# A hybrid decoder layer on one core: another pace for two cache streams, other places for the compressed sums, and the gate stage's first rows in halves

## The diff under test

Three things are changed. In stage 2 eight of the sixteen gathers of the compressed cache stay in the first part, now at tiles 5, 6 and 7 (2, 3 and 3); the other eight go to POOL's queue in the second part, behind the copies of the queries of tile 1 (two of them) and of each later tile (one each), into two buffers `late_ring` that lie where the first part's work buffers were. In stage 3 the pages of keys go at an even pace of 64 over 72 units from unit 0 and the values likewise from unit 22; `zA` and `aA` are doubled, `Csuf` shares the buffer of `labA`, and the log and weight units move to 18, 36, 54, 72 and 20, 38, 56, 74. And the first part of the rows comes in two DMAs of four blocks k each, with a cast and a subtraction for each, while POOL's first gather waits for both.

```diff
+        ring_at = acur[0]
...
+        NCA = 8
+        late_ring = [arena[:, ring_at + 2048 * n:ring_at + 2048 * n + 2048] for n in range(2)]
+        cmp_buf = lambda g: cring[g % 3] if g < NCA else late_ring[g % 2]
+        cmp_in = [sem(f"cmp_in{n}") for n in range(5)]
...
             def cmp_gather(g):
-                if g >= 3:
-                    pool.wait_ge(S2["cmp_half"], 5 * (g - 2))
+                if 3 <= g < NCA or g >= NCA + 2:
+                    pool.wait_ge(S2["cmp_half"], 5 * (g - (2 if g < NCA else 1)))
...
-            CMP_AT = (0, 0, 2, 2, 3, 3, 3, 3)
+            CMP_AT = (0, 0, 0, 0, 0, 2, 3, 3)
...
                         last = G.tensor_copy(QBbd[t % 2][r, a, hh, :], TT[r, 4 + a, cols])
                 last.then_inc(S2["bdB"], 1)
+                if t:
+                    pool.wait_ge(S2["bdB"], t + 1)
+                    if t == 1:
+                        pool.wait_ge(S2["av_done"], len(units))
+                        pool.wait_ge(S2["R_ready"], len(units))
+                    for g in range(NCA + t if t > 1 else NCA, NCA + t + 1):
+                        cmp_gather(g)
+                        cmp_sum(g)
...
-        zA, labA, Csuf, aA = (flatT[:, 6144 + 256 * n:6400 + 256 * n] for n in range(4))
+        zAs = [flatT[:, 6144 + 256 * n:6400 + 256 * n] for n in range(2)]
+        aAs = [flatT[:, 6656 + 256 * n:6912 + 256 * n] for n in range(2)]
...
+        labA = tmp(256)
+        Csuf = labA
+        PARTS = ((0, 0, 4), (0, 4, 8), (1, 0, 8), (2, 0, 8))
...
-        K_SPAN = ((0, 15), (18, 38), (42, 62), (66, 80))
-        V_SPAN = ((18, 37), (42, 61), (66, 79), (84, 91))
-        LOGS, WEIGHTS = (15, 38, 62, 80), (17, 41, 65, 83)
...
+        FIRST_V = 22
+        LOGS, WEIGHTS = (18, 36, 54, 72), (20, 38, 56, 74)
+        k_unit = lambda g: g * 72 // 64
+        v_unit = lambda g: FIRST_V + g * 72 // 64
...
-            for c in range(3):
+            for n, (c, k0, k1) in enumerate(PARTS):
                 cols = slice(c * TC, min(c * TC + TC, SEQ))
-                sy.dma_start(hT[:, :, cols], hT_d[:, :, cols]).then_inc(hT_in[c], 16)
+                sy.dma_start(hT[:, k0:k1, cols], hT_d[:, k0:k1, cols]).then_inc(hT_in[n], 16)
...
-                if w in (9, 17):
-                    queries(2 + (w == 17))
+                if w in (8, 14):
+                    queries(2 + (w == 14))
...
-            order = [(at_unit(K_SPAN, max(g - 3, 0)), 0, g) for g in range(64)] + [(at_unit(V_SPAN, max(g - 3, 0)), 1, g) for g in range(64)]
+            pool.wait_ge(hT_in[1], 16)
+            order = [(k_unit(g - 3), 0, g) for g in range(64)] + [(v_unit(g - 3), 1, g) for g in range(64)]
...
                 if u < 3:
-                    pe.wait_ge(xlow_ready, c + 1)
+                    pe.wait_ge(xlow_ready, 1 if c == 0 else c + 2)
...
                 for k in range(KD):
+                    if u == 0 and k == 4:
+                        pe.wait_ge(xlow_ready, 2)
...
                 if u in LOGS:
                     i = LOGS.index(u)
                     act.wait_ge(z_ready, i + 1)
+                    if i:
+                        act.wait_ge(suf_ready, i)
+                        act.wait_ge(X_done, i)
...
-                    if i:
-                        act.wait_ge(vA_used, 16 * i)
+                    if i >= 2:
+                        act.wait_ge(vA_used, 16 * (i - 1))
...
-                    if i:
-                        dve.wait_ge(aA_ready, i)
+                    if i >= 2:
+                        dve.wait_ge(aA_ready, i - 1)
```

More of the change, by code:

```diff
@@ L1812, in build @@
         mtmp = tmp(TC)
-        hT_in = [sem(f"hT_in{c}") for c in range(3)]
+        labA = tmp(256)
+        Csuf = labA
+        PARTS = ((0, 0, 4), (0, 4, 8), (1, 0, 8), (2, 0, 8))
+        hT_in = [sem(f"hT_in{c}") for c in range(4)]
         gate_in = [sem(f"gate_in{n}") for n in range(2)]
@@ L1827, in build @@
         NU = 96
[L1828 to L1839 removed]
+        FIRST_V = 22
+        LOGS, WEIGHTS = (18, 36, 54, 72), (20, 38, 56, 74)
+        k_unit = lambda g: g * 72 // 64
+        v_unit = lambda g: FIRST_V + g * 72 // 64
+        keys_at = {u: [g for g in range(64) if k_unit(g) == u] for u in range(NU)}
+        values_at = {u: [g for g in range(64) if v_unit(g) == u] for u in range(NU)}
+        column_at = {u: [b for b in range(NB) if v_unit(8 * b + 7) + 1 == u] for u in range(NU)}
         block = stage3.enter_context(nc.Block())
@@ L1980, in _ @@
             weights_high(0)
-            for c in range(3):
-                act.wait_ge(hT_in[c], 16 if c < 2 else 17)
+            for n, (c, k0, k1) in enumerate(PARTS):
+                act.wait_ge(hT_in[n], 16 if c < 2 else 17)
                 cols = slice(c * TC, c * TC + TC)
-                nc.scalar.copy(hTh[:, :, cols], hT[:, :, cols]).then_inc(xhigh_ready, 1)
+                nc.scalar.copy(hTh[:, k0:k1, cols], hT[:, k0:k1, cols]).then_inc(xhigh_ready, 1)
             for u in range(NU):
@@ L1997, in _ @@
                     act.wait_ge(z_ready, i + 1)
+                    if i:
+                        act.wait_ge(suf_ready, i)
+                        act.wait_ge(X_done, i)
                     nc.scalar.preload_act_table_set("natural_log_exp_and_others")
-                    chain(A(labA, zA, ACT.Abs))
+                    chain(A(labA, zAs[i % 2], ACT.Abs))
                     chain(A(labA, labA, ACT.Exp, scale=-1.0))
@@ L2042, in suffix @@
                 dve.wait_ge(lab_ready, i + 1)
-                chain(V.scalar_tensor_tensor(labA, zA, 0.0, labA, ALU.max, ALU.add))
+                z = zAs[i % 2]
+                chain(V.scalar_tensor_tensor(labA, z, 0.0, labA, ALU.max, ALU.add))
                 chain(V.tensor_tensor_scan(Csuf[:, ::-1], restart3[:, ::-1], labA[:, ::-1], 0.0, ALU.mult, ALU.add))
-                V.tensor_tensor(zA, zA, Csuf, ALU.subtract).then_inc(suf_ready, 1)
+                V.tensor_tensor(z, z, Csuf, ALU.subtract).then_inc(suf_ready, 1)
             def weights(i):
@@ L2058, in _ @@
             weights_low(0)
-            for c in range(3):
+            for n, (c, k0, k1) in enumerate(PARTS):
                 cols = slice(c * TC, c * TC + TC)
-                dve.wait_ge(xhigh_ready, c + 1)
-                V.tensor_tensor(hTl[:, :, cols], hT[:, :, cols], f32(hTh[:, :, cols]), ALU.subtract).then_inc(xlow_ready, 1)
-            dve.wait_ge(xlow_ready, 3)
+                dve.wait_ge(xhigh_ready, n + 1)
+                V.tensor_tensor(hTl[:, k0:k1, cols], hT[:, k0:k1, cols], f32(hTh[:, k0:k1, cols]), ALU.subtract).then_inc(xlow_ready, 1)
+            dve.wait_ge(xlow_ready, 4)
             later = 0
```

25 lines of the change are left out of this document (13 added, 12 removed).

## The computation

```
# branch A: stick-breaking attention, 4 heads x 64; past = strictly earlier rows
z = q . k / 8
after = reverse cumsum of log_sigmoid(-z), without the row itself
o_a = sum over k of exp(log_sigmoid(z) + after) * v
# branch B, its compressed part: the mean of every 64 cached rows (+ pe), times phi
kcmp = rmsnorm(mean64(cache_nsa_cmp_k[page_table]) @ phi_k);  vcmp likewise
# merge of the four branches A, B, C, M
x += w_out( sum_i sigmoid(h @ w_gate_i) * (branch_i @ w_branch_i) )
# then a mixture of experts on the result
```

## The kernel as it stood

| | |
|---|---|
| median of three runs | 2519.17 us (2505.08 to 2520.36) |
| profiled execution | 2508.7 us, span 2506.7 us |
| mean granted TensorE clock | 0.879 of full speed |
| PE busy | 2087.8 us, 83% of the span |
| DVE, ACT, POOL busy | 860.8, 531.9, 444.3 us |
| DMA | 301.24 MB, mean 120 GB/s |
| stage 2 in the span | about 639 to 1081 us |
| stage 3 in the span | about 1258 to 1855 us |

### Profiler output for the unedited kernel

One profiled execution on the slowest core, in us unless ns is written; L12 is line 12 of the kernel. 1 busy time (PEld: TensorE's weight loads), 2 busy tenths in 40 slices (PEclk: granted clock), 3 DMA queues, 4 the chain that ended last, 5 costly groups with the idle time before them and its releaser, 6 DMA issues. The chain is left out here.

```text
span 2506.7 us, 26092 instructions
## 1 busy us (share of the span) xinstructions
PE 2087.8 (83%) x9964; PEld 1497.1 (60%) x9964; DVE 860.8 (34%) x1418; ACT 531.9 (21%) x1125; POOL 444.3 (18%) x548
## 2 busy tenths in 40 slices
PE   1779899995767888879859899998979967999992
PEld 0225545553644567679658688877754436777771
DVE  0032332332233456545256455555211141111113
ACT  1102222222044545422022112121201000111110
POOL 0000000000156600010011221322200004333323
PEclk8879999997588979965879899999989978999996
DMA  6000010000132100054264554645521108999315
GB/s 270 14 22 23 29 38 25 23 15 13 50 118 101 51 1 1 1 196 139 70 190 135 162 191 147 203 131 192 156 94 68 50 10 366 390 361 365 126 42 227
DMA packets 136801, 301.24 MB, mean 120 GB/s; under 512 B 28364, under 2 KB 87429, under 8 KB 122181
## 3 DMA queue, kind: packets, MB, share of 16 engines
q0 software_dynamic: 43840, 197.23, 21.4%
q1 hardware_dynamic: 92870, 102.75, 12.7%
HBM read 294.77 MB, written 36.61 MB: 132 GB/s over the span
## 5 line engine op out<-in xcount | busy, mean ns | idle before, releaser
L784 PE MATMUL PS<-arena,OT 128*128 128x492 f32 (+1 forms) x720 | 335.3, 618 | 10.2 <-ACT small L490 7.5
L1944 PE MATMUL PS<-rows_high,gate_high 128*128 128x344 f32 x768 | 265.8, 346 | 21.1 <-DVE rows_low L2062 21.1
L1945 PE MATMUL PS<-rows_low,gate_high 128*128 128x344 f32 x768 | 249.5, 325 | 0.0
L1946 PE MATMUL PS<-rows_high,gate_low 128*128 128x344 f32 x768 | 249.3, 325 | 0.0
L784 PEld LDWEIGHTS PS<-arena,OT 128*128 128x128 f32 (+1 forms) x720 | 134.2, 192 | 177.1 <-issue 160.1
L1944 PEld LDWEIGHTS PS<-rows_high,gate_high 128*128 128x128 f32 x768 | 148.5, 193 | 46.2 <-issue 41.8
L1945 PEld LDWEIGHTS PS<-rows_low,gate_high 128*128 128x128 f32 x768 | 148.4, 193 | 3.5
L1946 PEld LDWEIGHTS PS<-rows_high,gate_low 128*128 128x128 f32 x768 | 148.2, 193 | 0.0
L2194 PE MATMUL PS<-TT,small 128*128 128x512 f32 (+1 forms) x288 | 136.8, 637 | 10.9 <-DMA TT<-in_w_out 10.9
L1888 POOL DMA_INDIRECT TT<-in_cache_sb_k,page_rows x64 | 62.6, 978 | 378.4 <-DVE TT L2034 343.3
L1950 PE MATMUL PS<-OT,small 128*128 128x344 f32 x384 | 126.5, 452 | 0.0
(11 more groups left out here) (491 smaller groups left out, 3352.3 us busy)
## 6 DMA issues: line engine op xcount, KB each, us to landing
gate<-in_w_in SPq DMA_DIRECT2D x32, 512.0 KB
slot_rows<-small SPq DMA_DIRECT2D x32, 512.0 KB, 3.7
arena<-in_w_in SPq DMA_DIRECT2D x1, 9840.0 KB
OT<-in_x_prompt SPq DMA_DIRECT2D x8, 512.0 KB
hT_scratch<-OT SPq DMA_DIRECT2D x8, 512.0 KB
small<-in_w_branch SPq DMA_DIRECT2D x32, 128.0 KB
arena_last<-in_x_prompt SPq DMA_DIRECT2D x8, 512.0 KB
normed_rows<-arena_last SPq DMA_DIRECT2D x8, 512.0 KB, 2.6
```

Of the source, the lines that this page charges most:

```text
L784: last = MM(bank(PBANK[c])[0:R, 0:CH], hTs[:, j, 0:R], W1[:, j, c * CH:(c + 1) * CH], start=(j == 0), stop=(j == KD - 1))
L1944: MM(G, H[:, k, :], hTh[:, k, cols], start=(k == 0), stop=False)
L1945: MM(G, H[:, k, :], hTl[:, k, cols], start=False, stop=False)
L1946: MM(G, L[:, k, :], hTh[:, k, cols], start=False, stop=(k == KD - 1))
```

## Forecast, written ahead of the run

PE, 83% busy, was taken to lose time idling and then running at half clock. Terms -50 + 12 - 4 - 23.5 = -65.5 took 2508.7 to 2443; 5 added for the median gave 2448 us, range 2415 to 2482.

## Measured

Run time went down by 2.6%.

The changed kernel takes **2448.15 us** (median of four, 2445.42 to 2449.80) against 2514.49 us before (four, 2505.08 to 2520.36): ratio **0.9739, 95% interval 0.9702 to 0.9775**. The forecast was 2448, range 2415 to 2482. The median agrees better than the terms do; the table shows which of them missed. The profiled execution took 2449.8 us, span 2447.8, mean granted clock 0.882 (0.879 before).

The account below looks back on a forecast made before the run.

Parts of the forecast that it names:

- Part one: Stage 2, stick breaking: waits for GpSimd's query copies and slow restarts go, -50 us, bounds -40 and -53.
- the borders: Stage 2, part one: transposes at three tile borders wait up to 1.7 us longer beside sums; 2 us taken as gain.
- Part two: Stage 2, second part: moved sums slow VectorE's chain, +12 us, bounds 0 and +30; GpSimd's queue costed at nothing.
- five sums over the chain: Stage 2, second part: five of eight sums lie over VectorE's chain, +2 us each, and clock loss twice.
- Rival A: Stage 2, second part: sums cost what they saved, +30 to +45 rather than +12, 2466 to 2481 us; 16%.
- First rows: Stage 3 start: halved rows and held-back key gathers start PE 6 to 8 us sooner; -4 taken, bounds -1 and -8.
- The bound by the third row part: Stage 3 start: third row part, ready only at 1287.6, limits the gain to at most 3.5 us unless it comes earlier.
- Stream: Stage 3: even pace removes value-page waits, excess 15.5 us instead of 39, -23.5 us, bounds -34 and -10.
- stray waits: Stage 3 stream: 2 us added to the 13.5 us for log steps, making the excess 15.5.
- unit 15's price: Stage 3: each moved log step costs 3.9 us, less 0.74 for three with a value page; 13.5 in all.
- Four nearly equal waits of 1.5 to 2.5 us: Stage 3, sign to look for: each log sum has such a wait, all but the first near 0.2 before.
- The allowance of 5 us: Whole kernel: half the profiled run's distance from the earlier median, added to 2443 for the new median.

Follow-up runs that it names:

- e8: Changed kernel with log steps one unit earlier and eleven gathers in part one of stage 2, five left in part two; 2429.2 us, 0.9679 of the kernel before.
- e2: Kernel before with only the paced stream, doubled buffers and moved log and weight units; 2490.14 us, 0.9927 of the kernel before.
- e1: Kernel before with only the stage-2 part of the change; 2473.8 us, 0.9859 of the kernel before.
- e5: Changed kernel with four of the five additions left out of each of the eight late sums; 2439.24 us, 0.9713 of the kernel before.
- e9: e8's first part, the five other sums at tiles 4 to 7, each held behind a VectorE chain; 2429.04 us, 0.9675 of the kernel before.
- e10: e4 with all eight late sums in pairs at tiles 4 to 7, not held; 2436.71 us, 0.9703 of the kernel before.
- e6: Changed kernel without GpSimd's wait for the first rows; 2447.72 us, 0.9750 of the kernel before.
- e11: Changed kernel, logs in their units, the next weight's cast and VectorE's low part moved behind them there; 2431.76 us, 0.9693 of the kernel before.
- e7: e4 with each late sum but the first held until VectorE has finished the tile's chain; 2429.89 us, 0.9684 of the kernel before.
- e4: Changed kernel with the four log steps one unit earlier, at 17, 35, 53 and 71; 2430.28 us, 0.9682 of the kernel before.

## Afterwards

### Why the prediction was right, and where not

**Part one, -50 forecast, -45.1 measured.** Mechanism right: five waits of 33.4 us gone, only the first 2.8 left, no new wait on ScalarE. Two sizes were wrong; they nearly cancel in e8, and here they do not. First, I priced a tile's first unit at 3.60; the causal block brings one matmul of 0.86 more, it takes 4.46, and five restarts gained 10.4 and not 14.7. Second, the borders: in before the transposes and the unit behind them lost 6.5 us to sums, of which I took 2 as gained. Where no sum holds up a border nearly all of it is gained, and that is e8 (143.2, so -49.5); in the changed kernel sums meet two borders and give 6.0 of it back. Forecast and fact differ by where the sums happened to stand, which I had not walked for part one. It is also the size of chance: the same instructions of part one take 187.5 us in e2 and 192.7 here before, and the new ones 145.0 in e1.

**Part two, +12 forecast, +10.7 measured.** Mechanism right, with e5 as its proof for 6.2 us: so much the additions give back. The sizes are off and the sum is close in part by luck. I had five sums over the chain at 2 us each; the trace has six that lengthen instructions of VectorE, by 7.6 us in all, some 1.3 a sum, and only four of them meet the chain of the merged rows. The wait for these rows is 5.0 us longer where I wrote 12. Four of the 10.7 us stand in the first tile, which has two of the sums; its result comes at 22.3, not 18.3 us into part two. The rest is within what part two differs by among profiles with the old stage 2, 207.2 to 209.9, or is not explained. The copies are never what TensorE waits for: a sum starts 5.4 to 6.1 us after its single gather, not the 7 I estimated. The Trainium skill, GPSIMD Engine Reference, section 8, Key points, names VectorE instructions of two SBUF inputs as those in contention; the 12-number product (0.17 to 1.94 us) agrees. Rival A, its price by number of moved sums, did not come: e9 moves five for nothing, e10 moves eight for 21 us over it.

**First rows, -4 forecast, -4.4 measured.** The bound by the third row part held, at 8.9 us earlier for the first unit (I wrote 7): the third unit waits 0.74 us for its rows. But e6, with the halves and without the hold, has -3.6, and the profiles with both have -2.8 to -5.9: holding back the key pages, which I counted as the larger part of the gain, adds nothing that can be told to the halves. The hold without the halves was not run.

**Stream, -23.5 forecast, -23.4 measured.** Page waits gone, as forecast, and no stray waits where I put 2 us. The log units cost 16.1 where I had 13.5: 4.9, 5.2 and 6.0 instead of 3.9 and three of 3.2, because the cast waited 1.67, 3.82 and 3.50 us for its weight where unit 15's waited 1.11. That is the term that was mis-sized: I took unit 15's price for all four, with the long cast waits of the earlier trace rows before me. The fourth cost nothing: the cast there waited for no DMA; that it was so because the last key page is used in unit 70 is not shown. Four nearly equal waits of 1.5 to 2.5 us were forecast; there were three of 3.2 to 3.7, and that 13.5 and the 2 for strays come near 16.1 is luck. e11 shows the cause to be the one named.

**The median.** Against its own sum, 2443, the profiled 2449.8 is 6.6 us high: stretches without a change +3.4, part one +4.9, the others -1.6. The allowance of 5 us for the low-lying execution of before was not borne out: 22 later executions of that kernel have the median 2510.25, beside which 2508.7 is an ordinary one. It covers the miss of part one by luck, so that 2448 and 2448.15 agree better than the terms allow.

### What to carry to other kernels

Work moved to GpSimd costs what it meets: look in VectorE's timeline for small instructions with two SBUF operands that end a chain, and put the sum behind that chain with a wait, not merely into a longer tile. In the profiles this freed the chain (e7, e9); no timing here confirms a gain. Before a sequence moves on an in-order engine, read what stands in front of it there; a cast that waits for its transfer ahead of urgent instructions, in three of four units, cost 16 us, and moving it behind them (e11) or them before it (e4) gave 16 to 18 us of the median back. And price the first unit of a row of loops by itself, not by the unit in flow.

### What was not expected

- A VectorE instruction of two SBUF operands that meets a GpSimd addition ends just behind it, however small: 12 numbers a partition 1.94 us instead of 0.17, 64 numbers 1.67 instead of 0.23. Even the `TENSOR_SCALAR` of 12 numbers, with one tensor operand, rose in the mean from 165 to 296 ns. Those with a PSUM operand kept 0.69, 0.28 and 0.43.
- Where TensorE had waited 3.21 us for the log sum, its next matmuls of 344 columns took 0.49 us in place of 0.32 until 1354.8, at a mean granted clock of 0.55 (1.00 before and after). The log unit lost 4.9 us by a wait of 3.2.
- The mean granted clock goes with an execution's time more closely than the smaller edits do: 0.890 and 0.883 to 0.887 are 10 to 17 us apart for the same kernel (e9).
